# Second layer of a hybrid backbone: two xbc blocks around the modulation blocks, ahead of the norm's root

## The diff under test

In layer 2 the blocks are ordered xbc 0, mod2 x8, xbc 1, kvd, q, pool 0 and so on. The two xbc blocks are multiplied with x times its gain, without the root; their rows' high parts are made by ScalarE (`early_rows`) and low parts by VectorE (`early_rest`) during the last MLP quarter of layer 1, and two more columns carry the shift. TensorE runs the last two sums of squares behind xbc 0. VectorE multiplies the result by the reciprocal root into `cpad` (`early_pair`), between the second and third h row, and ScalarE adds the shift's product. The transposes of q and k come two xbc blocks later (the first ones), or one. In layer 2 ScalarE makes its h rows ahead of the coming weight casts.

```diff
-        out += run(0, "mod1", 16) if l == 0 else run(l, "mod2", MOD_START, 32 - MOD_START)
+        out += run(0, "mod1", 16) if l == 0 else run(l, "xbc", 1) + run(l, "mod2", MOD_START, 32 - MOD_START) + run(l, "xbc", 1, 1)
         out += run(l, "kvd", 4) + run(l, "q", 4)
-        for name, i in IN_ORDER:
+        for name, i in IN_ORDER[2 * l:]:
...
+            if name == "xbc" and l and i < 2:
+                return early_out, i + 1
...
+                    pe.wait_ge(early_ready, 5)
+                    gemm_cm("xbc", 0, hx, lx, 0, True, False, T + 2)
+                    stats(1, 0, (6, 7))
                     for i in range(32 - MOD_START, 32):
                         gemm_mod(l, "mod2", i)
...
+                if l:
+                    pe.wait_ge(early_ready, 9)
+                    gemm_cm("xbc", 1, hx, lx, 4, False, True, T + 2)
                 for kq in range(4):
                     pe.wait_ge(h_ready, l * 2 * KT + 2 * kq + 2)
                     gemm_tm("kvd", kq, KVD_COLS)
...
-                        qk_transposes({7: (0, 1), 9: (2, 3), 10: (4,)}.get(i, ()))
+                        qk_transposes({7 + 2 * l: (0, 1), 9 + l: (2, 3), 10 + l: (4,)}.get(i, ()))
...
+                        if l and k % 4 == 0:
+                            done("xbc", k // 4)
                         act.wait_ge(t_ready, l * KT + k + 1)
...
+                def early_rows(k):
+
+                    act.wait_ge(coef_ready, (l + 1) * 2 + 1)
+                    for v, (a, b) in enumerate(SEG):
+                        ins = nc.scalar.activation(ahi[k][:, a:b], xT[:, k, a:b], ACT.Copy, scale=coefs[:, l + 1, 0, k, v:v + 1])
+                    ins.then_inc(early_hi, 1)
...
                 for kq in range(4):
+                    if l == 0:
+                        weights_to(SPLIT_AT[UNIT[l, "kvd", kq]] + 1)
+                    h_rows((2 * kq, 2 * kq + 1))
                     weights_to(SPLIT_AT[UNIT[l, "kvd", kq]] + 1)
-                    h_rows((2 * kq, 2 * kq + 1))
...
+                        if l and b == 0:
+                            act.wait_ge(early_out, m + 1)
+                            for v, at in enumerate((slice(2, 2 + CTX), slice(4 + CTX, 4 + T))):
+                                ins = nc.scalar.activation(cpad[:, m, at], cpad[:, m, at], ACT.Identity, bias=hbias[:, m, v:v + 1])
+                            ins.then_inc(cpad_ready, 1)
+                            continue
...
-                ahead("xbc", 0)
+                ahead(*IN_ORDER[2 * l])
...
-                    qk_copies({3: (0, 1), 4: (2, 3), 5: (4,)}.get(b, ()))
+                    qk_copies(({3: (0, 1), 4: (2, 3), 5: (4,)}, {4: (0, 1), 5: (2, 3, 4)})[l].get(b, ()))
...
+                def early_pair(rstd):
+
+                    dve.wait_ge(ssd_ready, l * KT)
+                    dve.wait_ge(state_out, l * 64)
+                    for m in range(2):
+                        psum = bank[BANKS[l, "xbc", m][0]]
+                        done("xbc", 1, m)
+                        nc.vector.tensor_copy(hbias[:, m, :], psum[:, T:T + 2])
+                        nc.vector.tensor_tensor(cpad[:, m, 2:2 + CTX], psum[:, 0:CTX], rstd[:, 0:CTX], ALU.mult)
+                        nc.vector.tensor_tensor(cpad[:, m, 4 + CTX:4 + T], psum[:, CTX:T], rstd[:, CTX:T], ALU.mult)\
+                            .then_inc(early_out, 1)
...
                         if k % 2:
                             weights_to(SPLIT_AT[UNIT[l, "kvd", k // 2]] + 1)
+                        if l and k == 1:
+                            early_pair(rstd)
...
                 softplus()
                 ahead("q", 3)
-                ahead("xbc", 0)
+                units = IN_ORDER[2 * l:]
+                ahead(*units[0])
                 qk_norm()
-                ahead("pool", 0)
+                if l == 0:
+                    ahead("pool", 0)
                 conv((0, 1))
-                ahead("pool", 1)
+                ahead(*IN_ORDER[3 + l])
                 qk_rope()
...
+                def early_rest(k_range):
+                    for k in k_range:
+                        dve.wait_ge(early_hi, k + 2)
+                        for v, (a, b) in enumerate(SEG):
+                            ins = nc.vector.scalar_tensor_tensor(alo[k][:, a:b], xT[:, k, a:b], coefs[:, l + 1, 0, k, v:v + 1],
+                                                                 ahi[k][:, a:b].bitcast(F32), ALU.mult, ALU.subtract)
+                        ins.then_inc(early_ready, 1)
...
+                            early_rest({1: (0, 1), 2: (2, 3), 3: (4, 5, 6, 7)}.get(b, ()))
```

More of the change, by code:

```diff
@@ L396, in backbone_step @@
         shift_hi = sem("shift_hi")
+        early_hi, early_ready, early_out = sem("early_hi"), sem("early_ready"), sem("early_out")
         root_ready, qkss_ready, qkroot_ready, yroot_ready = (sem("root_ready"), sem("qkss_ready"), sem("qkroot_ready"),
@@ L508, in _ @@
             for l in range(DEPTH):
-                for i in range(32 - MOD_START, 32 if l else 0):
-                    mod(l, "mod2", i)
+                if l:
+                    tall(l, "xbc", 0, w_in_r, l * D, C_XBC)
+                    for i in range(32 - MOD_START, 32):
+                        mod(l, "mod2", i)
+                    tall(l, "xbc", 1, w_in_r, l * D + 512, C_XBC)
                 def first_mod2(name, i):
@@ L633, in claim @@
                     return bank[b]
+                hx, lx = ([t[:, k, :] for k in range(KT)] for t in (ahi_all, alo_all))
                 def halves(u):
@@ L996, in out_transposes @@
                         ins.then_inc(ytm_done, 1)
-                hx, lx = ([t[:, k, :] for k in range(KT)] for t in (ahi_all, alo_all))
                 for q in range(4):
@@ L1021, in _ @@
                             out_transposes((j - 11, j - 10))
-                if l + 1 < DEPTH:
-                    stats(l + 1, 0, (6, 7))
-                else:
+                if l + 1 == DEPTH:
                     out_transposes((6, 7))
@@ L1429, in _ @@
                         if l + 1 < DEPTH and q == 3:
-                            squares(l + 1, 0, 2 * b)
-                            squares(l + 1, 0, 2 * b + 1)
+                            if b == 0:
+                                done("mlp", 16 * q + 7)
+                                act.wait_ge(modc_ready, (l + 1) * 2 + 1)
+                                nc.scalar.copy(ahi_all[:, :, T:T + 2], modcs[:, l + 1, 0:8, :]).then_inc(early_hi, 1)
+                            for k in (2 * b, 2 * b + 1):
+                                squares(l + 1, 0, k)
+                                early_rows(k)
                         elif q == 3 and b >= 2:
@@ L1527, in _ @@
                 norm_rows()
-                if l:
-                    dve.wait_ge(ssd_ready, l * KT)
-                    dve.wait_ge(state_out, l * 64)
                 for a, b in ((0, 2), (2 + CTX, 4 + CTX), (4 + T, 6 + T)):
@@ L1553, in qk_norm @@
                     nc.vector.tensor_reduce(ssq, rtmp.rearrange("p t (h d) -> p t h d", d=HD), AX_X, ALU.add).then_inc(qkss_ready, 1)
-                    ahead("xbc", 1)
+                    ahead(*units[1])
                     dve.wait_ge(qkroot_ready, l + 1)
@@ L1898, in _ @@
                             add_to_x(k, 40, bank[BANKS[l, "mlp", 16 * q + 8 + k][0]], x_mlp)
+                        if l + 1 < DEPTH and q == 3:
+                            if b == 0:
+                                dve.wait_ge(early_hi, 1)
+                                nc.vector.tensor_tensor(alo_all[:, :, T:T + 2], modcs[:, l + 1, 0:8, :],
+                                                        ahi_all[:, :, T:T + 2].bitcast(F32), ALU.subtract).then_inc(early_ready, 1)
+                            early_rest({1: (0, 1), 2: (2, 3), 3: (4, 5, 6, 7)}.get(b, ()))
         @block.gpsimd
```

## What the kernel has to compute

```python
def layer(x, cvec, p, ctx):
    sh1, sc1, g1, sh2, sc2, g2 = modulation(cvec, p['w_mod'], p['b_mod'])
    h = rmsnorm(x, p['norm1_g']) * (1.0 + sc1) + sh1
    mix, ctx_tensors = token_mixers(h, p, ctx)
    x = x + g1 * mix
    h = rmsnorm(x, p['norm2_g']) * (1.0 + sc2) + sh2
    return x + g2 * (jnp.square(jax.nn.relu(h @ p['w_mlp1'])) @ p['w_mlp2']), ctx_tensors

# token_mixers: h @ w_in gives pool_u, q, k, v, z, xbc (1536 columns), dt, gates
q = rmsnorm(q) ; k = rmsnorm(k)          # then rotated and attended
xbc = jax.nn.silu(depthwise_conv(xbc, p['conv_w'], p['conv_b']))   # 5 taps over time
xs, Bs, Cs = jnp.split(xbc, ...)         # then a chunked state space scan
```

## Where the time went without the edit

| | before |
|---|---|
| time, median of 3 runs | 1506.45 us |
| profiled execution: time / span | 1502.93 / 1501.1 us |
| TensorE matmul busy | 1450.3 us, 97% |
| VectorE busy | 878.7 us, 59% |
| ScalarE busy | 678.0 us, 45% |
| chain that ended last, by engine | PE 86%, DVE 7%, ACT 4%, issue 2%, DMA 1% |

### Its profile

The page is one execution under the profiler, slowest core; times in us unless marked ns, Lnnn a source line. Parts: engine busy times, 40 slices in busy tenths (PEclk is TensorE's granted clock), DMA queues, the critical chain, the costliest instruction groups (busy, mean ns, idle before and its releaser), DMA issues.

```text
span 1501.1 us, 20942 instructions
## 1 busy us (share of the span) xinstructions
PE 1450.3 (97%) x8335; PEld 1324.0 (88%) x8335; DVE 878.7 (59%) x1423; ACT 678.0 (45%) x1180; POOL 113.8 (8%) x107
## 2 busy tenths in 40 slices
PE   6899999999999999999998999999999999999998
PEld 2799778788899899999987997887889999999998
DVE  2686545765466645455546876567745666555563
ACT  3855543433544524242428566443435454334351
POOL 0002000430001000000010030032300010000000
PEclk9999999999999999999999999999999999999999
DMA  9556653132434665655646442223343434444441
GB/s 321 178 183 200 210 170 112 54 115 84 140 113 143 191 199 171 212 181 174 221 130 183 123 116 71 85 72 97 84 113 112 127 118 123 125 127 126 127 127 42
DMA packets 187334, 210.25 MB, mean 140 GB/s; under 512 B 10798, under 2 KB 156006, under 8 KB 187238
## 3 DMA queue, kind: packets, MB, share of 16 engines
q1 hardware_dynamic: 187238, 208.93, 45.3%
HBM read 204.97 MB, written 3.93 MB: 139 GB/s over the span
## 4 chain that ended last, share of the span: by engine, by line
PE 86%; DVE 7%; ACT 4%; issue 2%; DMA 1%; SPq 0%; ACTq 0%; DVEq 0%
PE bank L647 22%; PE bank L648 22%; PE bank L649 22%; PE bank L661 3%; PE bank L662 3%; PE bank L663 3%; DVE tb L1545 2%; PE bank L679 1%; PE seg_ps L679 1%; PE y_ps L892 1%; PE y_ps L915 1%; PE seg_ps L779 1%; PE y_ps L795 1%; DVE wlo L1462 1%; PE y_ps L805 1%
## 5 line engine op out<-in xcount | busy, mean ns | idle before, releaser
L1462 DVE TENSOR_TENSOR wlo<-raw,whi 128x1024 fp32r<-128x1024 f32 (+1 forms) x288 | 352.6, 1231 | 246.1 <-ACT whi L1053 245.0
L1053 ACT CAST whi<-raw 128x1024 fp32r<-128x1024 f32 (+1 forms) x288 | 297.1, 1037 | 326.9 <-PE bank L649 176.8
L647 PE MATMUL bank<-ahi,whi 128*128 128x384 f32 (+1 forms) x1280 | 443.0, 346 | 0.0
L648 PE MATMUL bank<-alo,whi 128*128 128x384 f32 (+1 forms) x1280 | 433.6, 339 | 0.0
L649 PE MATMUL bank<-ahi,wlo 128*128 128x384 f32 (+1 forms) x1280 | 433.2, 338 | 0.0
L647 PE MATMUL bank<-bhi,whi 128*128 128x384 f32 x768 | 262.4, 342 | 0.9 <-ACT arena_s L1105 0.9
L648 PE MATMUL bank<-blo,whi 128*128 128x384 f32 x768 | 259.4, 338 | 0.0
L649 PE MATMUL bank<-bhi,wlo 128*128 128x384 f32 x768 | 259.4, 338 | 0.0
L647 PEld LDWEIGHTS bank<-ahi,whi 128*128 128x128 f32 x1280 | 241.6, 189 | 14.5 <-issue 13.1
L648 PEld LDWEIGHTS bank<-alo,whi 128*128 128x128 f32 x1280 | 241.7, 189 | 3.9 <-issue 3.3
L649 PEld LDWEIGHTS bank<-ahi,wlo 128*128 128x128 f32 x1280 | 241.7, 189 | 0.0
(11 more groups left out here) (232 smaller groups left out, 1389.4 us busy)
## 6 DMA issues: line engine op xcount, KB each, us to landing
raw<-in_w_mlp_dram SPq DMA_DIRECT2D x128, 512.0 KB, 3.7
raw<-in_w_in_dram SPq DMA_DIRECT2D x104, 512.0 KB, 3.8
raw<-in_w_mod_dram SPq DMA_DIRECT2D x96, 512.0 KB, 6.1
raw<-in_w_ssd_o_dram SPq DMA_DIRECT2D x16, 512.0 KB, 3.5
raw<-in_w_out_dram SPq DMA_DIRECT2D x16, 512.0 KB, 3.5
raw<-in_w_pool_o_dram SPq DMA_DIRECT2D x8, 512.0 KB, 3.8
raw<-in_w_attn_o_dram SPq DMA_DIRECT2D x8, 512.0 KB, 3.5
raw<-in_w_in_dram SPq DMA_DIRECT2D x8, 256.0 KB, 3.3
```

The lines of the kernel that those rows point to most:

```text
L647: nc.tensor.matmul(dst, uh[:, k, tm_cols(m)], hi[k0 + k], start=first and k == 0, stop=False)
L648: nc.tensor.matmul(dst, uh[:, k, tm_cols(m)], lo[k0 + k], start=False, stop=False)
L1053: nc.scalar.copy(dst, src).then_inc(hi_ready, 1)
L1462: nc.vector.tensor_tensor(rest, full, top.bitcast(F32), ALU.subtract).then_inc(lo_ready, 1)
```

## Expected

TensorE, busy 97% of the span, was taken to bound the kernel. The terms -0.5 + 6 + 3 gave +8.5 us, taken as +7 since stalls may overlap slack: 1513.5 us, range 1504 to 1520.

## Measured

New time over old: 1.0065, so slower.

The changed kernel takes 1515.08 us (median of 6 runs, 1513.61 to 1518.3) against 1506.99 us before (6 runs, 1504.0 to 1508.64): a ratio of 1.0065, 95% interval 1.0049 to 1.0082, so slower by 0.65%, which is 9.8 us of 1507; the medians themselves differ by 8.1 us. The forecast was 1513.5 us, range 1504 to 1520.

A forecast was written before the change was run, and what follows sets the result against it.

The forecast's parts named there:

- start -0.5: Start of layer 2: TensorE idles 5 to 6 us again, kvd ends some 8 us later; gain about 0.5 us.
- behind q +6: Behind q in layer 2: a TensorE stall near 4 us plus about 2 us at the fifth xbc pair's weights.
- end +3: Behind the last xbc block: the k transpose waits for ScalarE's copy of the block before; costs about 3 us.
- a stall near 4 us: First x transposes: 5.7 us of slack against 8.6 us of missing blocks, plus a later weight cast; stall near 4 us.
- One weight cast moves, about 2.5 us: Behind q: one weight cast moves behind ScalarE's bias and first tap, about 2.5 us.
- About 2 us more where the weights follow the second convolution: Fifth xbc pair, behind q: its weights follow the second convolution, stalling TensorE about 2 us more.
- The way to faster: Start of layer 2: second xbc block without a hole, VectorE keeping pace, 5.91 us idle filled; about 1501 us.

## Afterwards

### Why the prediction was right

The forecast was +7 us with a sum of +8.5 (start -0.5, behind q +6, end +3); the medians differ by 8 us, and the profiled executions by 0.4, 7.1 and 4.2 us in these three stages, and 1.6 us behind them. The places and the waits were foreseen. That the number came so near is in part luck: the forecast had no half clock in it, which cost 3.2 us behind q and 1.7 at the end, and it had a wait of 2 us that did not occur; and the three stages of the profiled executions add to 11.7 us, not 8.5. (Against the kernel before the changed kernel has a ratio of 1.0065; gains below are differences of such ratios, good to some 3.4 us each.)

**The main cause of the slower time** is that taking two blocks of matmuls (8.4 us) from behind q uncovers VectorE's and ScalarE's work there, and that the moved transposes add a wait of their own, while the start gains nothing. In the profile of the changed kernel TensorE waits 1.93 and 1.95 us for SiLU rows at the first x transposes, and 4.01 us for ScalarE's copy at the last k transpose; the kernel before had neither. Of the 13.3 us between the two profiled executions 7.1 lie behind q and 4.2 at the end, half clock behind these waits included. With the second block moved directly behind the first, one weight cast put earlier and the transposes put back, the kernel took 1504.85 us against 1504.26 us before, a ratio of 1.0002 (0.9987 to 1.0017), so no loss of over 2.6 us is left in the early work itself. The two blocks are still missing behind q in that kernel and cost 4.0 us there in the trace; 2.5 us saved at the start pay for the larger part.

- *Start, "gain about 0.5 us": right, off by 0.9.* The prediction said that the root comes 4 us later (788.34 against 784.96 us, in a run half a microsecond ahead), that TensorE idles 5 to 6 us again ahead of the second xbc block (5.72 us), that VectorE waits in its new eviction (3.81 us), and that kvd ends 8 us later (8.8, counted from the same sums of squares). All of it is in the trace. It laid the delay of the next h rows to VectorE's wait alone; the fifth row is held by ScalarE's own wait of 3.98 us for the block's matmuls. It laid the hole to the place of the weight cast; with these weights cast first the kernel took 1515.03 us and the hole was still 4.21 us, because their load is issued only at 789.33 us. With the block moved directly behind the first one the hole went and 2.3 us came back by the ratios (1512.01 us, ratio 1.0050).
- *Behind q, "a stall near 4 us": right*, 3.88 us in two waits. Its terms (8.6 us of missing blocks less 5.7 of slack, and 2.5 for the cast) add to 5.4 us, though, and no reason was given for taking 4. The blocks take 8.44 us by the trace, and the transposes wait for the SiLU rows behind the convolution, so the slack was nearer 5 us; counted from the first q matmul the convolution began only 1.7 us later than before, although VectorE waited 3.91 us for the cast ahead of it. *"One weight cast moves, about 2.5 us": right*: with the cast alone put forward VectorE's wait fell from 3.91 to 1.32 us and the kernel took 1511.92 us (ratio 1.0045).
- *"About 2 us more where the weights follow the second convolution": this step missed.* That wait did not occur in the changed kernel. In its place TensorE ran at half clock behind the two waits, from 853.1 to 860.0 us, which makes up the other 3.2 of the stage's 7.1 us. The wait, 1.71 us, came to light in the three kernels in which the cast was put forward and the clock stayed full here. The half clock hid it.
- *End, "about 3 us": the mechanism was right, the size low.* The wait measured 4.01 us, and the half clock behind it (to about 911.5 us) added some 1.7; the 1.7 us of idle at the first prob transposes was saved. Sum 4.2 us in the trace; with the transposes put back alone the wait was gone and the kernel took 1512.42 us (ratio 1.0045), 3 us less.
- *The way to faster*, that the second block starts without a hole and VectorE keeps pace, was tried in its first half: with the second block directly behind the first there was no hole. It gave 2.3 us, not 5.9: kvd is then paced by ScalarE's h rows, which start 3.9 us later than before, and ahead of the third ScalarE waits 2.42 us more for a weight load that also comes later.

**Left open.** 1.6 us of the profiled difference lie behind 1000 us, in a stretch of 3.4 us at half clock near 1014 us. The profiled execution of before lacks it, and all seven with the change have one there (from 1004 to 1017 us). The execution of before had one of the highest mean clocks of that kernel's runs (0.993; they range from 0.987 to 0.993) and is the only one profiled, so this may be one execution against another, and no run ties it to a part of the change. The half clock behind the second prob transposes is open too. It lasted 6.8 us in all three kernels with the transposes put back and 3.4 us in two others, and did not come in the changed kernel, the one before and the one with the second block directly behind the first, though TensorE waits 1.93 or 1.94 us there in each. No kernel was run that takes away the two last waits behind q.

### What to carry to other kernels

Before filling a hole on the bounding engine with blocks from further on, look at what those blocks cover where they are now: here 8.4 us of matmuls stood where VectorE and ScalarE had under 6 us of slack, and the waits came up there. What goes ahead of a serial chain (sums of squares, root, reciprocal, rows) delays the chain by its own length, and a block that is to fill the hole must have its weights loaded, cast and split before the hole begins. A change of the blocks' order moves the loads of those behind as well. Where the clock can fall behind a short wait, compare several executions before a gain of 3 us is believed: the profiled one here gave such a gain back further on. Where a transpose needs the copy of the one before it, it wants a block of matmuls between itself and that copy; as the last item of a stage it has none.

### What the runs showed of the hardware

Two waits of under 2 us, with three transposes between them, were enough to bring TensorE's granted clock to half: 1.00 in the window from 848 us, at which it was busy without a break, 0.52 from 853.5 to 860.3 us behind the waits of 1.93 and 1.95 us. The Trainium skill, page "TensorE: Matmul & The Clock Gate", section "A second HAM failure mode: psum-queue depth-cycling", tells of a kernel in which short idle times between groups of matmuls make the clock swing between its two levels; that short waits are enough for it, the trace bears out with these numbers. With one such wait (1.80 us) at the same place the clock stayed at 1.00 from 852 to 866 us, and it stayed at 1.00 through waits of 1.58, 1.42 and 0.29 us between kvd blocks.

The same waits did not always have the same effect. Behind the pair of 1.93 and 1.95 us the half clock lasted 6.8 us in the changed kernel and 3.4 us in the one with the transposes put back (pair 1.92 and 1.95 us). Behind the wait of 1.93 or 1.94 us at the second prob transposes it was 6.8 us in that kernel, 3.4 us in the one with the cast put forward, and none in the changed kernel and in the kernel before. A wait can therefore cost more than its length (3.88 us of waits became 7.1 us here), but how much more differed between these profiled executions.
